# Block 0's feed-forward rows without the norm's root, the root applied at the gate's bank and behind its activation, and a new opening order

### Which function is being tuned?

```python
def _rmsnorm(x, g):
    var = jnp.mean(xf * xf, axis=-1, keepdims=True)
    return (xf * lax.rsqrt(var + EPS) * g).astype(x.dtype)
...
    h = _rmsnorm(x, p['norm_mix'])
    z = jnp.einsum('btd,de->bte', h, p['w_in'])
    # z is cut into xl (conv, RG-LRU), gl (gelu gate) and us (S5); both groups give y_lru and y_ssm
    mix = jnp.concatenate([_rmsnorm(y_lru, p['norm_lru_out']), _rmsnorm(y_ssm, p['norm_ssm_out'])], axis=-1)
    x = x + jnp.einsum('bte,ed->btd', mix, p['w_out'])
    h2 = _rmsnorm(x, p['norm_ffn'])
    ff = jax.nn.silu(jnp.einsum('btd,df->btf', h2, p['w_gate'])) * jnp.einsum('btd,df->btf', h2, p['w_up'])
    x = x + jnp.einsum('btf,fd->btd', ff, p['w_down'])
...
    y_prompt = _rmsnorm(yp, norm_final)
```

### What was edited?

For block 0 alone, the rows of the feed-forward are now split from the residual times the gain, without the root of the norm. Each gate bank is multiplied by the root (`rstd2`) on VectorE, goes through Silu on ScalarE, and is multiplied by the root again on GpSimd, which stands for the root of the up product. The norm's sum and root come behind the first gate product, and six of the eight rows are made while the last output projection still reads its input, chunk by chunk (`mix_read`). The root's activation table is asked for ahead of the wait for the sum. In `FIRST`, some hundred steps behind the start of block 0's gates (`ga`, `bx`, `s5`) stand in another order; its end is shown.

```diff
-..., ('glu', 0), ('glu', 1), ('oa', 0), ('wc', 5), ('ns', 0), ('oa', 1), ('oa', 2), ('ms', 0), ('ms', 1), ('oa', 3),
- ('out', 0), ('out', 1), ('out', 2), ('out', 3), ('out', 4), ('out', 5), ('out', 6), ('out', 7), ('sq2', 0),
- ('n2', 0), ('h2', 0), ('h2', 1), ('x', 0, 1), ('h2', 2), ('h2', 3), ('gl', 3, 1), ('ge', 3, 1), ('gg', 2, 1), ('gg', 3, 1)]
+..., ('glu', 0), ('glu', 1), ('wc', 5), ('oa', 0), ('ge', 2, 1), ('ns', 0), ('x', 0, 1), ('oa', 1), ('ms', 0), ('ms', 1),
+ ('oa', 2), ('oa', 3), ('gg', 2, 1), ('out', 0), ('out', 1), ('out', 2), ('out', 3), ('out', 4), ('out', 5), ('out', 6),
+ ('h2', 0), ('out', 7), ('gl', 3, 1), ('gg', 3, 1), ('ge', 3, 1), ('h2', 1), ('h2', 2), ('sq2', 0)]
@@ steps
             out += [step] if step else []
+            if (b, place) == (0, 0):
+                out.append(("n2", 0, 0))
...
+        RAW_PARTS = (range(0, 6), (6,), (7,))
@@ gpsimd
+                elif kind == "gate" and b == 0:
+                    po.wait_ge(gate_act, j + 1)
+                    po.tensor_tensor(f_g[:, j % 2, 0:width(0)], f_g[:, j % 2, 0:width(0)], rstd2[:, 0:width(0)], ALU.mult)\
+                      .then_inc(gate_scaled, 1)
@@ scalar
             def root(step):
+                act.preload_act_table(ACT.Sqrt)
                 bank, tk = wait_m(act, step), width(step[1])
...
+            def scaled_silu(j):
+                act.wait_ge(gate_free, j + 1)
+                act.activation(f_g[:, j % 2, 0:T0], f_g[:, j % 2, 0:T0], ACT.Silu).then_inc(gate_act, 1)
...
+                    if (kind, b) == ("h2", 0):
+                        for k in RAW_PARTS[j]:
+                            act.wait_ge(mix_read, min(k + 1, KD - 1))
+                            wait_row(act, 0, k)
+                            act.activation(act_hl[0][:, k, 0, 0:tk], x_acc[0][:, k, 0:tk], ACT.Copy, scale=v1(G_FFN + k)).then_inc(h_hi, 1)
+                        continue
@@ tensor
+                    if (b, j) == (0, KD - 1):
+                        for k in range(KD):
+                            ins = three(acc[:, bank, 0:tk], lambda s: w_hl[UNIT[step] % RING][:, s, k * P:(k + 1) * P],
+                                        lambda s: act_hl[0][:, k, s, 0:tk], k == 0, k == KD - 1)
+                            if k < KD - 1:
+                                ins.then_inc(mix_read, 1)
+                        ins.then_inc(m_full, 1)
+                        continue
@@ vector
+            def scaled_gate(j):
+                if j == 0:
+                    v.wait_ge(p_done, GP)
+                    v.wait_ge(rstd_done, NORM_N[("n2", 0)] + 1)
+                v.wait_ge(gate_full, j + 1)
+                if j >= 2:
+                    v.wait_ge(ff_lo, j - 1)
+                tt(f_g[:, j % 2, 0:T0], acc[:, GATE, 0:T0], rstd2[:, 0:T0], MUL).then_inc(gate_free, 1)
...
+                    if (kind, b) == ("h2", 0):
+                        for k in RAW_PARTS[j]:
+                            v.wait_ge(h_hi, split_at(kind, b) + k + 1)
+                            stt(act_hl[0][:, k, 1, 0:tk], x_acc[0][:, k, 0:tk], v1(G_FFN + k), act_hl[0][:, k, 0, 0:tk].bitcast(F32),
+                                MUL, SUB).then_inc(h_lo, 1)
                         continue
...
                 elif kind == "up":
                     c = chunk(b, j)
-                    v.wait_ge(gate_free, c + 1)
+                    if b == 0:
+                        v.wait_ge(gate_scaled, c + 1)
+                    else:
+                        v.wait_ge(gate_free, c + 1)
                     v.wait_ge(up_full, c + 1)
```

More of the change, by code:

```diff
@@ L90 @@
 X_LOAD = 14
-FIRST = [('x', 0), ('pa', 0), ('sq1', 0), ('h1', 0), ('sq1', 1), ('xr', 0, 1), ('sq1', 2), ('pq', 0), ('pb', 0), ('sq1', 3), ('h1', 1), ('tb', 0), ('h1', 2), ('n1', 0), ('h1', 3), ('sq1', 0, 1), ('h1', 0, 1), ('tb', 1), ('us', 0), ('us', 1), ('ts', 0), ('sq1', 1, 1), ('ue', 0), ('tr', 0), ('tt', 0), ('pc', 0), ('c1', 0), ('h1', 1, 1), ('ue', 1), ('us', 2), ('us', 3), ('ck', 0), ('zst', 0), ('ue', 2), ('cs', 0), ('sq1', 2, 1), ('sq1', 3, 1), ('ue', 3), ('tb', 2), ('c1', 1), ('zst', 1), ('h1', 2, 1), ('cs', 1), ('zst', 2), ('h1', 3, 1), ('zst', 3), ('ts', 1), ('xl', 0), ('ck', 1), ('xe', 0), ('tr', 1), ('ks', 0), ('ks', 1), ('c1', 2), ('ge', 0), ('ts', 2), ('c1', 3), ('gl', 0), ('tb', 3), ('cs', 2), ('n1', 0, 1), ('ck', 2), ('ue', 0, 1), ('tt', 1), ('ck', 3), ('bm', 0), ('cs', 3), ('ks', 2), ('us', 0, 1), ('ue', 1, 1), ('bm', 1), ('zst', 0, 1), ('tr', 2), ('tt', 2), ('gg', 0), ('ks', 3), ('us', 1, 1), ('bt', 0), ('zl', 0), ('us', 2, 1), ('bm', 2), ('bt', 1), ('kt', 0), ('vs', 0), ('bm', 3), ('ts', 3), ('cv', 0), ('gl', 1), ('us', 3, 1), ('bt', 2), ('vs', 1), ('tr', 3), ('bt', 3), ('tt', 3), ('vs', 2), ('ge', 1), ('ue', 2, 1), ('ue', 3, 1), ('vs', 3), ('xe', 1), ('pl', 0), ('gg', 1), ('fv', 0), ('ft', 0), ('xl', 1), ('zst', 1, 1), ('zst', 2, 1), ('ft', 1), ('fv', 1), ('zl', 1), ('ft', 2), ('ge', 2), ('gl', 2), ('fy', 0), ('ga', 0), ('gg', 2), ('cv', 1), ('mv', 0), ('bx', 0), ('ga', 1), ('fv', 2), ('bx', 1), ('la', 0), ('s5', 0), ('zst', 3, 1), ('lb', 0), ('ge', 3), ('lc', 0), ('zl', 2), ('gl', 3), ('s5', 1), ('ld', 0), ('ld', 1), ('xe', 2), ('xl', 2), ('cv', 2), ('xe', 3), ('xl', 3), ('s5', 2), ('s5', 3), ('cv', 3), ('ga', 2), ('gl', 0, 1), ('zl', 3), ('s5', 4), ('ga', 3), ('bx', 2), ('s5', 5), ('gst', 0), ('bx', 3), ('ge', 0, 1), ('xe', 0, 1), ('xl', 0, 1), ('la', 1), ('s5', 6), ('s5', 7), ('gl', 1, 1), ('lb', 1), ('gg', 3), ('ge', 1, 1), ('s5', 8), ('s5', 9), ('lc', 1), ('gst', 1), ('gld', 0), ('ld', 2), ('s5', 10), ('s5', 11), ('ld', 3), ('xe', 1, 1), ('gld', 1), ('nls', 0), ('xl', 1, 1), ('gg', 0, 1), ('s5', 12), ('s5', 13), ('wc', 0), ('gst', 2), ('xl', 2, 1), ('nls', 1), ('gg', 1, 1), ('s5', 14), ('s5', 15), ('xl', 3, 1), ('gs', 0), ('xe', 2, 1), ('wc', 1), ('wc', 2), ('wc', 3), ('s5', 16), ('xe', 3, 1), ('s5', 17), ('nl', 0), ('ml', 0), ('wc', 4), ('gst', 3), ('gs', 1), ('gld', 2), ('gld', 3), ('ge', 2, 1), ('gs', 2), ('gs', 3), ('ml', 1), ('gl', 2, 1), ('glu', 0), ('glu', 1), ('oa', 0), ('wc', 5), ('ns', 0), ('oa', 1), ('oa', 2), ('ms', 0), ('ms', 1), ('oa', 3), ('out', 0), ('out', 1), ('out', 2), ('out', 3), ('out', 4), ('out', 5), ('out', 6), ('out', 7), ('sq2', 0), ('n2', 0), ('h2', 0), ('h2', 1), ('x', 0, 1), ('h2', 2), ('h2', 3), ('gl', 3, 1), ('ge', 3, 1), ('gg', 2, 1), ('gg', 3, 1)]
@@ new lines @@
```

(30 more changed lines are left out.)

### What does the profiler show before the change?

How to read it: one execution, slowest core, us unless ns; L and a number is a source line. 1 busy time by engine, 2 the same in 40 slices (tenths; PEclk the granted TensorE clock), 3 DMA queues, 4 the chain that set the end, 5 groups by cost and what they waited for, 6 DMA issues and landing times.

```text
span 2230.7 us, 29692 instructions
## 1 busy us (share of the span) xinstructions
PE 2177.8 (98%) x11398; PEld 2068.9 (93%) x11398; DVE 1482.3 (66%) x2416; ACT 1058.3 (47%) x1429; POOL 368.4 (17%) x407
## 2 busy tenths in 40 slices
PE   8998999999999999999999999999999999999997
PEld 4555899999999999999999999999999999999997
DVE  8688555768566667866674787566658875665444
ACT  5354443556443466464444556444565454432232
POOL 6234100000111012311110132201103401100001
PEclk9998999999999999999999999999999999999999
DMA  8895333333335345633444465335345733343331
GB/s 254 249 285 169 133 105 119 108 121 121 104 122 184 130 141 169 188 114 113 145 153 144 145 176 164 114 114 180 118 140 155 185 119 110 114 145 125 121 122 61
DMA packets 221339, 322.39 MB, mean 145 GB/s; under 512 B 114896, under 2 KB 152400, under 8 KB 220944
## 3 DMA queue, kind: packets, MB, share of 16 engines
q1 hardware_dynamic: 221072, 320.28, 46.9%
q0 software_dynamic: 128, 0.23, 0.0%
HBM read 291.76 MB, written 29.08 MB: 144 GB/s over the span
## 4 chain that ended last, share of the span: by engine, by line
PE 89%; DVE 6%; ACT 2%; POOL 1%; issue 1%; DMA 0%; POOLq 0%; SPq 0%; DVEq 0%; ACTq 0%
PE acc L1049 27%; PE acc L1051 26%; PE acc L1050 26%; PE acc L1145 5%; PE acc L1156 1%; PE acc L1178 1%; DVE rstd L1381 1%; PE acc L1169 1%; DVE act_hl L1255 1%; PE acc L1168 1%; DVE w_hl L1255 1%; DVE x_acc L1255 1%; POOL tmp L737 1%; ACT act_hl L1022 0%; DVE c1t L1255 0%
## 5 line engine op out<-in xcount | busy, mean ns | idle before, releaser
L1049 PE MATMUL acc<-act_hl,w_hl 128*128 128x416 f32 x2448 | 866.8, 354 | 9.3 <-DVE act_hl L1255 7.5
L1051 PE MATMUL acc<-act_hl,w_hl 128*128 128x416 f32 x2448 | 854.0, 349 | 0.0
L1050 PE MATMUL acc<-act_hl,w_hl 128*128 128x416 f32 x2448 | 853.9, 349 | 0.0
L1255 DVE TENSOR_TENSOR w_hl<-w_raw,w_hl 128x1024 fp32r<-128x1024 f32 x416 | 515.0, 1253 | 61.1 <-ACT w_hl L834 60.0
L1049 PEld LDWEIGHTS acc<-act_hl,w_hl 128*128 128x128 f32 x2448 | 460.5, 188 | 20.7 <-DVE act_hl L1255 11.9
L1050 PEld LDWEIGHTS acc<-act_hl,w_hl 128*128 128x128 f32 x2448 | 461.2, 188 | 2.2 <-issue 1.8
L1051 PEld LDWEIGHTS acc<-act_hl,w_hl 128*128 128x128 f32 x2448 | 460.4, 188 | 1.2
L834 ACT ACTIVATE w_hl<-w_raw 128x1024 fp32r<-128x1024 f32 x416 | 431.1, 1052 | 45.2 <-DMA w_raw<-in_w_ffn 45.1
L1255 DVE TENSOR_TENSOR x_acc<-x_acc,acc 128x416 f32<-128x416 f32 x480 | 266.7, 584 | 178.0 <-PE acc L1051 173.7
L737 POOL TENSOR_TENSOR tmp<-tmp 128x416 f32<-128x416 f32 x117 | 145.8, 1246 | 1244.1 <-ACT tmp L845 1188.4
L1049 PE MATMUL acc<-ff_hl,w_hl 128*128 128x416 f32 x880 | 312.2, 355 | 4.5 <-issue 4.5
(11 more groups left out here) (191 smaller groups left out, 1869.5 us busy)
## 6 DMA issues: line engine op xcount, KB each, us to landing
w_raw<-in_w_ffn SPq DMA_DIRECT2D x330, 512.0 KB, 3.7
w_raw<-in_w_in SPq DMA_DIRECT2D x60, 512.0 KB, 3.5
w_raw<-in_w_out SPq DMA_DIRECT2D x40, 512.0 KB, 3.3
s5y<-y_dram SPq DMA_DIRECT2D x64, 256.0 KB, 4.2
s5v<-v_dram SPq DMA_DIRECT2D x64, 128.0 KB, 4.0
x_acc<-in_x SPq DMA_DIRECT2D x4, 1664.0 KB, 7.4
out_y<-x_acc SPq DMA_DIRECT2D x8, 832.0 KB, 6.7
s5t<-t_dram SPq DMA_DIRECT2D x32, 162.0 KB, 4.1
```

Of the source, the lines that this page charges most:

```text
L1049: pe.matmul(out, w(0), x(0), start=first, stop=False)
L1050: pe.matmul(out, w(0), x(1), start=False, stop=False)
L1051: return pe.matmul(out, w(1), x(0), start=False, stop=last)
L1255: return v.tensor_tensor(out, x, y, op)
```

### How fast was the old version?

| | before |
|---|---|
| median of 3 runs | 2232.72 us |
| span of the profiled execution | 2230.7 us |
| TensorE busy | 2177.8 us (98%) |
| VectorE busy | 1482.3 us (66%) |
| ScalarE busy | 1058.3 us (47%) |
| GpSimd busy | 368.4 us (17%) |
| TensorE busy in 168 to 224 us, granted clock | 47.70 of 56 us, 0.88 |
| TensorE busy in 224 to 280 us, granted clock | 51.91 of 56 us, 0.97 |
| TensorE busy in 336 to 392 us, granted clock | 56.00 of 56 us, 1.00 |

### Faster or slower?

The edit hardly moved the run time (+0.2%).

The changed kernel took 2235.42 us (median of 17 runs, 2234.5 to 2238.18) against 2232.35 us for the kernel before (17 runs, 2228.94 to 2233.1): a ratio of 1.002 with a 95% interval of 1.0013 to 1.0026. It is slower by about 3 us. The forecast was 2226.5 us.

The account below looks back on a forecast made before the run. TensorE, busy 98% of the span, was taken to bound the kernel. The sum was 2232.7 - 4 (rows) + 1 (first gate) - 3 (opening order) = 2226.7 us; predicted 2226.5 us, 8 times in 10 between 2220.5 and 2232.0.

Parts of the forecast that it names:

- Four microseconds come back at the raw rows: Block 0's feed-forward rows: raw rows made during the last output projection end TensorE's pauses, giving back about 4 us.
- up to 1 us had been allowed: First gate of block 0: it waits for root and reciprocal, about one up product, losing 0 to 1 us.
- the price of 4.5 us: Before block 0's feed-forward rows: TensorE's standstills between pairs of rows, with short waits around them, take 4.5 us.
- The per-gate chain fits behind the 4.5 us up product: Each gate of block 0: VectorE product, Silu and GpSimd product, about 2.4 us, fit behind the 4.5 us up product.
- Two to three microseconds from the opening order: Opening: spreading s5 steps with block 1's products between them takes back 2 to 3 us of TensorE's 7.5 us wait.
- Early root tables bring nothing: Norm's root: asking for its table early gains nothing, since the last root's table is already loaded before its bank fills.
- The rival that was named: Block 0's 22 gates: in-order VectorE and GpSimd free each bank 0.3 us late, about 2234 us; slower by over 0.2%: 0.09.

### Why was the prediction wrong?

The forecast was 2226.5 us, faster by 6 us; measured was 2235.42 us, slower by 3 us (ratio 1.002, interval 1.0013 to 1.0026).

**The main cause.** In block 0 each gate now needs a product on VectorE, a Silu that waits for it and a product on GpSimd that waits for the Silu. All engines take their work in a fixed order that was laid out around a gate step at which VectorE and GpSimd waited for nothing. With the new operations they stand and wait, with block 1's ready scans, squares, sums and weight splits behind them, and TensorE comes to need those before they are made. Measured by the starts of the same matmuls in the two traces, TensorE loses 9.4 us between 447 and 603 us. With both products left out it loses nothing there (the lead over the kernel before is 4.14 us ahead of the stretch and 4.18 us behind it) and the kernel takes 2229.26 us. With two products of the same size put back as mere work, waiting for no bank of their own gate and awaited by nobody, it takes 2230.22 us and loses 1.6 us there. So of the 6.2 us between the changed kernel and the one without the products, the work costs 1 to 2 us and the waits, with the half clock that followed two of them, 4 to 5 us. That is more than the 3 us by which the kernel without them beats the kernel before.

**"Four microseconds come back at the raw rows": right in the mechanism, with some luck in the size.** TensorE's pauses of 0.86, 0.92 and 0.92 us between pairs of rows are gone; between 252 and 308 us it no longer stands still at all, the first gate included, for which up to 1 us had been allowed. But the price of 4.5 us was read from four waits, and the longest of them lies elsewhere, in the output projections 37 us earlier:

```profile
240.62 0.55 PE L1049 MATMUL acc<-act_hl,w_hl 128*128 128x416 f32 x1 [1.77 <-DVE act_hl L1255]
```

It was not removed: in the changed kernel two waits of 0.97 and 0.90 us stand in that stretch. The pauses at the rows add up to 2.70 us. The gain was larger all the same: from the norm's sum of block 0's S5 output, near 229 us, to the first down product (the first matmul of the feed-forward's last set) the changed kernel needs 71.8 us and the one before 78.1 us, 6.4 us less by the unrounded times. Of this 1.3 us is a half-clock stretch of 3.4 us at 241 us that did not occur, and 5.1 us lies at the rows: the 24 matmuls of the first gate product took 8.6 us with their pauses before and 4.8 us after, and the norm's sum 2.2 and 1.1 us.

**"The per-gate chain fits behind the 4.5 us up product": the step that failed.** The prediction added up the chain (VectorE's product, Silu and GpSimd's product, 2.4 us), set it against the up product and charged nothing for it. As a latency this holds: the waits of TensorE that grew are none of them for a free gate bank. But it took only the chain's own length and not what stands behind it in each queue, and that, with the 1.6 us that the work alone loses, made the 9.4 us. The largest case: VectorE stood idle for 2.69 us until the bank of gate 14 was full, while two scans of block 1 lay ready behind that step. They came late, the weight split behind them came late, and TensorE waited 3.16 us (0.62 us of it because GpSimd's product ran beside the first scan step and stretched one of its operations). With those scans put one place ahead of the wait, and nothing else changed, that wait fell to 1.26 us and the kernel to 2233.1 us. The second case: squares behind the delayed Silu and sums behind GpSimd's 1.42 us product made TensorE wait 2.60 us for a norm's sum instead of 0.7 us.

**Half clock behind the waits was not in the sum.** The two long waits were each followed by 3.4 us at the lower of the two clock levels, with matmuls that start 0.35 us apart instead of 0.19 us. Read from how far the two traces drift apart there, they cost 1.6 and 1.55 us, a third of the 9.4 us.

**GpSimd's product: under-rated.** Without it alone the kernel took 2230.17 us, 5.2 us less than with it. The waits for the weight split (2.54 us) and the sum (1.73 us) were only shortened, but no half clock followed them. In the first of these waits the whole difference of 0.62 us is the stretched operation named above; how the rest is shared between the wait for GpSimd and such stretching was not separated.

**"Two to three microseconds from the opening order": not seen, the second term that failed.** At that same norm's sum the trace before stands at 228.97 us and the changed one at 228.84 us, and over the eight kernels traced the six with the new order average 228.8 us and the two with the old one 228.7 us. With the old opening order under the new rows the kernel took 2236.33 us, 0.9 us more than the change, with overlapping ranges; against the kernel before as timed beside each the difference is 2.3 us, so a small gain is not excluded. Steps were moved about, but TensorE's waits in the opening were moved with them: the wait for the s5 states fell from 7.5 to 6.4 us, while that for the first split mixer rows rose from 2.5 to 4.6 us. The sum also took the term at its upper end, 3 us.

**Added up from the two traces:** 0.1 us won in the opening, 1.3 us by the half clock that did not occur and 5.1 us at the rows, 9.4 us lost behind. That makes 2.9 us slower; the two profiled spans differ by 2.8 us.

**"Early root tables bring nothing": not tested alone,** and no row speaks against it. In the trace before, the last root's table load ended 0.9 us before the root began.

**The rival that was named** had the right mechanism, engines that work in order and block at the gate, but spread 0.3 us evenly over 22 gates and got 2234 us (22 times 0.3 over 2226.7 us is 2233.3). In fact most gates cost nothing: the lead is 6.50 us at the first run of down products, at 307 us, and 6.46 us at the seventh, at 447 us. All of the loss lies in the four intervals behind that, up to 603 us. It deserved far more than the 9% that "slower" was given.

**Does another order help?** With all three per-gate operations queued at the up step the kernel took 2233.02 us: the two long waits went, but VectorE then waited 19.3 us in nine pieces for GpSimd's product, and TensorE lost 6.8 us in other places. In both orders that were tried the chain over three engines waited somewhere in each queue.

### What carries over to other kernels?

Where every engine follows one fixed order, cost a new operation by what stands behind it in its queue, not by whether its own result comes in time: go through the trace before and ask which ready steps are now behind a wait they do not need, and how soon TensorE needs them. How busy an engine is does not tell: between 448 and 504 us, where most was lost, VectorE had been busy for 34 of 56 us, and between 392 and 448 us, where nothing was lost, for 41. A factor that is moved off one product and onto every later one pays once and is charged many times; here 6.4 us was won once and 9.4 us lost over a few gates. Work without waits was cheap here (1 to 2 us for 22 products on each of two engines, with VectorE busy for 129.85 of the 180 us between 440 and 620 us); such work inside a dependency was not.

### What did the runs show of the hardware?

**A GpSimd operation stretches some VectorE operations, up to 2.5 times.** In the changed kernel the low part of the hidden rows, which reads two tiles in SBUF, took 573 to 586 ns in 14 cases and 1,476 to 1,481 ns in the 7 that overlapped a GpSimd product. One of them; the GpSimd product beside it ran from 496.39 to 497.81 us:

```profile
496.78 1.48 DVE L1288 TENSOR_TENSOR ff_hl<-f_g,ff_hl 128x416 fp32r<-128x416 f32 x1
```

Three VectorE operations with one input in PSUM ran beside a GpSimd operation that had begun before them, and took 579, 581 and 589 ns, within the range of such operations alone. The Trainium skill, page "GPSIMD Engine Reference", section "1. Specifications", names contention between the two engines for VectorE instructions "with two SBUF inputs"; the trace agrees, and gives it a size: 0.9 us for a 128 by 416 operation. It goes both ways: GpSimd's product took 1.07 to 1.10 us in 20 of 21 cases in the kernel where VectorE stood waiting for it, and mostly 1.41 us in the changed kernel, where it began 0.75 us behind the start of a weight split on VectorE. The split then kept its 1.2 us. The stretching is not the main cause of the loss: in the kernel with the work but not the waits it adds up to 5.2 us between 440 and 607 us, against 4.8 us in the changed kernel, and that kernel took only 2230.22 us.

**A wait of the same length is followed by half clock in one kernel and not in another.** The 2.60 us wait for the sum was followed by it in the changed kernel and not in the one with the scans moved. A wait of 1.03 us near 1,750 us, the same in all eight traces, was followed by it in four of them and not in the others, among these the kernels before and after. Here the kernel before and the one with both products left out, where the first matmul took 0.68 us instead of 0.43:

```profile
1751.45 0.43 PE L1049 MATMUL acc<-ff_hl,w_hl 128*128 128x416 f32 x1 [1.03 <-issue]
```

```profile
1747.04 0.68 PE L1075 MATMUL acc<-ff_hl,w_hl 128*128 128x416 f32 x1 [1.03 <-issue]
```

That stretch cost 1.5 us there. One kernel can thus move by a microsecond or more with no change to its waits: the kernel before alone ranged from 2228.8 to 2233.5 us, with a mean granted clock of 0.995 in its fastest execution and 0.992 in its slowest. Differences of that size are read from the place in the trace at which they arise, not from the total.
